# The order of the high and low matmuls at the end of an accumulation group

### What does this kernel compute?

```python
x = x + 0.5 * swiglu(rms_norm(x, ffn1_norm[l]), ffn1_w_gate[l], ffn1_w_up[l], ffn1_w_down[l])
...
proj = h @ w_in
...
proj = h @ rec_w_in[j]
```

### What was edited?

In the last pair of a group the two matmuls come in the same order as in every other pair, high and then low. The low one carries the end of the accumulation (`stop`) and the signal `pe_unit`.

```diff
-                        if stops and k == nk - 1:
-                            nc.tensor.matmul(banks[b][:, 0:S], lo, x[:, 0:S], start=False, stop=False)
-                            last = nc.tensor.matmul(banks[b][:, :], hi, x, start=False, stop=True)
-                        else:
-                            nc.tensor.matmul(banks[b][:, :], hi, x, start=starts and k == 0, stop=False)
-                            last = nc.tensor.matmul(banks[b][:, 0:S], lo, x[:, 0:S], start=False, stop=False)
+                        stop = stops and k == nk - 1
+                        nc.tensor.matmul(banks[b][:, :], hi, x, start=starts and k == 0, stop=False)
+                        last = nc.tensor.matmul(banks[b][:, 0:S], lo, x[:, 0:S], start=False, stop=stop)
                         t += 1
                 last.then_inc(pe_unit, 1)
```

### Where does the old version spend its time?

One profiled execution on the slowest core, in us unless ns is written; L12 is line 12 of the kernel. 1 busy time (PEld: TensorE's weight loads), 2 busy tenths in 40 slices (PEclk: granted clock), 3 DMA queues, 4 the chain that ended last, 5 costly groups with the idle time before them and its releaser, 6 DMA issues.

```text
span 3477.8 us, 59148 instructions
## 1 busy us (share of the span) xinstructions
PE 3413.6 (98%) x19584; PEld 2961.1 (85%) x19584; DVE 2368.0 (68%) x3637; ACT 1727.2 (50%) x2503; POOL 408.8 (12%) x442
## 2 busy tenths in 40 slices
PE   8999999999999999999999999999999999999999
PEld 7888888887888878888888888888888888888888
DVE  6666666676766856666666677786666668666666
ACT  5444444454444645444444456754444446455454
POOL 1000000011122301000000011210423331101010
PEclk9999999999999999999999999999999999999999
DMA  6566666564455644666666565556545545554545
GB/s 226 184 194 185 187 187 181 182 180 127 151 158 149 191 145 147 189 186 184 188 187 183 185 184 168 193 173 183 150 146 149 150 148 176 158 155 141 163 143 159
DMA packets 167930, 592.48 MB, mean 170 GB/s; under 512 B 18320, under 2 KB 22672, under 8 KB 167712
## 3 DMA queue, kind: packets, MB, share of 16 engines
q1 hardware_dynamic: 166688, 587.11, 55.3%
q10 hardware_dynamic: 1152, 4.19, 0.3%
HBM read 589.14 MB, written 2.10 MB: 170 GB/s over the span
## 4 chain that ended last, share of the span: by engine, by line
PE 50%; issue 11%; DVE 4%; ACT 1%; POOL 1%; DVEq 0%; ACTq 0%; POOLq 0%
PE bank L399 28%; PE bank L400 14%; PE bank L397 2%; PE bank L599 2%; DVE w_low L1218 1%; PE bank L396 1%; PE bank L613 1%; POOL rstd L1780 1%; DVE normed L1263 1%; ACT w_high L809 1%; POOL work L1828 1%; DVE residual L1253 0%; DVE increment L1250 0%; PE bank L484 0%; PE bank L491 0%
## 5 line engine op out<-in xcount | busy, mean ns | idle before, releaser
L399 PE MATMUL bank<-normed,w_high 128*128 128x512 f32 x5820 | 2108.3, 403 | 14.5 <-DVE w_low L1218 10.2
L1218 DVE TENSOR_TENSOR w_low<-w_raw,w_high 128x1024 fp32r<-128x1024 f32 (+1 forms) x1120 | 1372.8, 1234 | 489.0 <-ACT w_high L809 466.0
L400 PE MATMUL bank<-normed,w_low 128*128 128x256 f32 x5820 | 1635.3, 281 | 0.0
L809 ACT ACTIVATE w_high<-w_raw 128x1024 fp32r<-128x1024 f32 (+1 forms) x1120 | 1166.3, 1043 | 631.0 <-PE bank L400 611.4
L399 PEld LDWEIGHTS bank<-normed,w_high 128*128 128x128 f32 x5820 | 1097.4, 189 | 266.7 <-issue 17.8
L400 PEld LDWEIGHTS bank<-normed,w_low 128*128 128x128 f32 x5820 | 1102.8, 189 | 21.7 <-issue 7.7
L399 PE MATMUL bank<-mixed,w_high 128*128 128x512 f32 x2268 | 813.0, 399 | 6.4 <-DVE increment L1250 6.2
L400 PE MATMUL bank<-mixed,w_low 128*128 128x256 f32 x2268 | 636.7, 281 | 0.0
L826 ACT ACTIVATE parts<-bank 128x256 f32<-128x256 f32 x520 | 198.5, 382 | 835.2 <-PE bank L397 835.0
L399 PEld LDWEIGHTS bank<-mixed,w_high 128*128 128x128 f32 x2268 | 426.9, 188 | 102.6 <-issue 6.7
L400 PEld LDWEIGHTS bank<-mixed,w_low 128*128 128x128 f32 x2268 | 429.1, 189 | 9.3 <-issue 0.5
(11 more groups left out here) (249 smaller groups left out, 2362.7 us busy)
## 6 DMA issues: line engine op xcount, KB each, us to landing
w_raw<-w_hg SPq DMA_DIRECT2D x128, 512.0 KB, 3.6
w_raw<-w_att SPq DMA_DIRECT2D x128, 512.0 KB, 3.6
w_raw<-w_up1a SPq DMA_DIRECT2D x64, 512.0 KB, 4.0
w_raw<-w_up1b SPq DMA_DIRECT2D x64, 512.0 KB, 4.0
w_raw<-w_up2a SPq DMA_DIRECT2D x64, 512.0 KB, 4.1
w_raw<-w_up2b SPq DMA_DIRECT2D x64, 512.0 KB, 4.1
w_raw<-w_rg SPq DMA_DIRECT2D x64, 512.0 KB, 4.3
w_raw<-w_up1c SPq DMA_DIRECT2D x48, 512.0 KB, 4.2
```

The source lines that it names most:

```text
L399: nc.tensor.matmul(banks[b][:, :], hi, x, start=starts and k == 0, stop=False)
L400: last = nc.tensor.matmul(banks[b][:, 0:S], lo, x[:, 0:S], start=False, stop=False)
L809: A_(wh[slot][:, 0:width], raw[slot][:, 0:width], ACT.Copy).then_inc(wh_done, 1)
L1218: TT(wl[slot][:, 0:width], raw[slot][:, 0:width], wh[slot][:, 0:width].bitcast(F32), ALU.subtract).then_inc(wl_done, 1)
```

### How long did it take before?

| what | value |
|---|---|
| median time, three runs | 3480.59 us |
| the profiled execution: its time, its span | 3479.54 us, 3477.8 us |
| TensorE matmuls (PE) busy | 3413.6 us, 98% |
| weight loads (PEld) busy | 2961.1 us, 85% |
| VectorE busy | 2368.0 us, 68% |
| ScalarE busy | 1727.2 us, 50% |
| mean granted TensorE clock | 0.995 |
| high matmuls inside groups (L399) | 5820 + 2268, mean 403 and 399 ns |
| low matmuls inside groups (L400) | 5820 + 2268, mean 281 ns |
| last low of a group (L396) | 388 + 228, mean 282 ns |
| last high of a group (L397) | 388 + 228, mean 398 and 397 ns |

### Did it help?

The edit hardly moved the run time (-0.43%).

The kernel after takes 3466.76 us in the median of 20 runs, the kernel before 3480.45 us in its 20. One run of before took 5422.37 us; it counts as slow and is left out of what follows, which compares fast runs alone. The ratio of the means is then 0.9957, with a 95% interval of 0.9942 to 0.9972: 0.4% faster.

What follows compares the result with a forecast made beforehand. TensorE was taken as the bound, busy 98% of the span. Swapping the last pair changes 0.12 + 0.23 us into 0.23 + 0.12 us, so the sum is zero and the forecast 3480.6 us, range 3475 to 3488.

Steps and rivals of the forecast that it cites:

- TensorE sets the pace without gaps where the change acts: Around the swapped matmuls, TensorE is busy 98% of the span and mid-phase matmuls start back to back.
- the sum of the swap is zero: At each of 616 group ends, the last pair takes 0.35 us in either order, so the time stays 3480.6 us.
- two low matmuls in a row: At a group's end before the change, consecutive low matmuls start 0.12 us apart, leaving no gap to win by separating them.
- the eviction: After a group's last matmul, the bank copy starts 0.03 us behind its modelled end, 298.47 either way; bank release stays too.
- The way to a slower end: At 616 group ends, a bank wait or loop branch outlasts the low matmul's 0.12 us; 0.02 us each gives 3492.9 us.

### Why was the prediction wrong?

The main cause: with the order high, low kept throughout, each feed-forward is one unbroken alternation of over 2000 pairs (a pair is one high and one low matmul), and it stays for its whole length in one of two paces, 353.3 or 346.7 ns a pair. The old order at each group's end broke the alternation and put it back to the slow pace nearly every time. In the profiled execution of after, 500 us in the second feed-forward hold 2886 matmuls in place of 2836. A kernel that keeps the order except in eight pairs, placed so that both feed-forwards turn fast, took 3451.31 us; with two of the eight moved by two places, so that both stay slow, 3479.66 us.

The prediction was 3480.6 us, with a chance of 0.04 for a gain of over 0.2%. The median fell by 0.4%.

- That TensorE sets the pace without gaps where the change acts: right. In the stretches from 100 to 600 and from 1500 to 2000 us it is busy for all 500 us, before and after.
- That the sum of the swap is zero, 0.12 + 0.23 = 0.23 + 0.12 us: this is the step that failed. It took the distance after a high and after a low matmul as fixed. They are 236, 233 and 241 ns and 113, 117 and 120 ns in turn in the slow pace. In the fast one they are 230 ns and 116 to 117 ns, or they alternate between 231 and 233 ns and between 112 and 117 ns. The order of the matmuls bears on which pace goes on. At the two decimals of the timeline, the 6.67 ns a pair (1.9%) were hardly seen: the prediction used both 0.23 and 0.24 us for the distance after a high matmul. Over some 8700 pairs they are up to 58 us, if all were slow and then all fast.
- That two low matmuls in a row had no gap to win: right for the place itself, measured against the slow pace. With such a pair moved to the middle of the last unit of each group, the place took 0.71 us for two pairs' worth, the slow pace, and the kernel 3479.62 us. The cost lies in the pairs behind it, up to the next such place, which it mostly leaves at the slow pace.
- That the eviction (ScalarE's copy of the bank) and with it the release of the banks don't move: borne out for the eviction at the places looked at. It starts 0.20 us behind the next group's first matmul, before (298.50 - 298.30) and after (300.33 - 300.13). With every group ending high, low but a swapped pair in its middle, the time was that of before, so the end of the group on the short matmul is worth nothing that can be measured.
- The way to a slower end, that a low matmul covers too little of a wait or a branch at the group's end: it didn't show. Idle time ahead of the high matmuls is 14.1 + 6.4 us after and 14.5 + 6.4 us before, and the group's ends are passed by streams of over 2000 pairs with no break.
- The range, 3475 to 3488 us, fits the scatter of the kernel before, whose three times were 4.4 us apart. Such times say nothing on how the kernel after would scatter: its runs lie from 3448 to 3479 us. The median of 3466.76 us is the mixed case. Of the two executions that were profiled, one had one feed-forward fast (3470.21 us) and the other both (3455.78 us). That the five runs near 3478 us had none is likely, since the kernel whose eight swapped pairs leave both slow took 3479.66 us, but none of them was profiled.

### What carries over to other kernels?

When TensorE is the bound, read its pace as the number of matmuls in a stretch in which it is busy throughout, not as the length of a record; two per cent can hide there while busy share, waits and clock all stay the same. A wide, stepped spread of the run times can be a sign that long streams settle in different paces, and one profile shows only one draw. An irregular place in an otherwise periodic stream may cost nothing by itself and much by what it does to the stream behind it, so test it by moving it.

### What did the runs show of the hardware?

- A stream of alternating 512 and 256 column matmuls with a weight load each, at a granted clock of 1.00, runs at 353.3 or 346.7 ns a pair. The slow pace repeats every three pairs (1060 ns), the fast one every three (1040 ns) or every two (693 ns). The stream holds its pattern for over 2000 pairs and 700 us.
- The Trainium skill (TensorE: Matmul & The Clock Gate, Back-to-back issue gap) gives N / 2.4 + 2.5 ns, for N columns at the full clock, as the gap of a single isolated matmul. By it a pair would be an estimated 215.8 + 109.2 = 325 ns. The traces of this case have 230 to 241 ns and 112 to 120 ns in a settled stream; the measurement decides here.
- Which pace a stream takes varies from execution to execution of one program (2832 and 2886 matmuls in the same 500 us), but a swapped pair acts on it in a way that could mostly be read from one trace and then used. With four swapped pairs at the start of each feed-forward, placed by what stands ahead of them, both feed-forwards went fast in one profiled execution (2887 matmuls in 500 us) and stayed slow in the other (2832).
- What in the chip makes the two paces isn't shown by any run. The profiles speak against three sources: the mean granted clock is 1.00 in all these stretches, TensorE has no idle time in them, and the other engines do the same work for each matmul (DMA share 0.58 to 0.61).
